# A decoder step on eight cores: another lead for each stage, a small operation later, and a shorter list of final waits

## The diff under test

`LEADS` replaces `LEAD`: the lead at which the first tile of a pair falls back in rank depends on the pair and on the stage in which that tile is (0: first FFN, 1: GLA, 2: second FFN, 3: keys and values, 4: third FFN, 5: attention, 6: last FFN). Three constants of the planner change: the span of time within which steps count as startable together (`TIE`), the weight of rank for ACT and DVE steps (`FAVOUR`), and the margin after a weight transfer for the sample tile's steps (`ROOM`). The small DVE operation `neg`, which negates four columns of the constants `c0` for the GLA gate, is put in at the prologue's end and not near its start. At the program's end SyncE waited for the final count of every semaphore of the program; now it waits for those of the output transfers only, and for all of these but the last pair's odd tile (`y1`) ahead of that tile's first store.

```diff
-LEAD = 24 * 2048
+LEADS = ((19, 24, 24, 19, 22, 27, 22), (24, 23, 24, 19, 24, 21, 21))
...
-    TIE = 0.15
-    FAVOUR = 0.02
-    ROOM = 1.5
+    TIE = 0.05
+    FAVOUR = 0.03
+    ROOM = 2
...
+        self.stage = [0] * 5
...
-        return (lambda: 10) if t % 2 else (lambda: 0 if self.prog[0] - self.prog[1] <= LEAD else 20)
+        if t % 2:
+            return lambda: 10
+        return lambda: 0 if self.prog[0] - self.prog[1] <= 2048 * LEADS[t // 2][self.stage[t]] else 20
...
         yield do(SP, ("c0",), 0.1, [], A_END * 512, sem="c0")
-        yield do(DVE, ("neg",), 0.1)
         yield do(PL, ("zk",), 2.4)
...
         yield do(SP, ("c4",), 0.1, [], 32768, sem="c4")
+        yield do(DVE, ("neg",), 0.1)
...
+    ends = [s for s in W.count if s.startswith(("y0", "y1", "ys", "ko", "vo", "vs", "stp", "sts"))]
     for name in W.order[SP]:
+        if name == ("y", 3, 0):
+            for s in ends:
+                if not s.startswith("y1"):
+                    w.wait_ge(sems[s], W.count[s])
         kinds[name[0]](*name[1:])
-    for s, total in W.count.items():
-        w.wait_ge(sems[s], total)
+    for s in ends:
+        w.wait_ge(sems[s], W.count[s])
```

More of the change, by code:

```diff
@@ L1078, in tile @@
         yield need(lambda: self.did("c4"))
+        self.stage[t] = 1
         yield from self.norm(t, "gla")
         yield from (self.gla_s() if t == SMP else self.gla(t))
+        self.stage[t] = 2
         yield from self.norm(t, "f1")
         yield from self.ffn(t, 1)
+        self.stage[t] = 3
         yield from self.tables(t, 0)
@@ L1086, in tile @@
         yield from self.kv(t)
+        self.stage[t] = 4
         self.apply(t, "f2")
         yield from self.ffn(t, 2)
+        self.stage[t] = 5
         yield from self.tables(t, 1)
@@ L1093, in tile @@
         yield from self.project(t)
+        self.stage[t] = 6
         yield from self.norm(t, "f3")
```

## What the kernel has to compute

```python
# prompt: 2048 tokens per core, from an empty state; samples: 4 x 8 tokens per core, with state and cache
for layer in range(2):
    x = x + 0.5 * swiglu_ffn(rmsnorm(x), w_in[layer, 0], w_out[layer, 0])   # 1024 -> 2 x 2688 -> 1024
    h = rmsnorm(x)
    y = gla_mixer(h) if layer == 0 else dilated_window_attention(rope(rmsnorm(h @ w_q)), k, v) @ w_o
    x = x + y
    x = x + 0.5 * swiglu_ffn(rmsnorm(x), w_in[layer, 1], w_out[layer, 1])
    if layer == 0:
        k, v = shared_kv(rmsnorm(x))       # read by the attention of layer 1
# returned: x of both groups, the GLA states, the new keys and values
```

## Baseline

| | before |
|---|---|
| median of the runs | 2324.28 us |
| the profiled execution: its own time, its span | 2319.17 us, 2317.6 us |
| spans of the eight cores | 2311.1 to 2317.6 us |
| granted TensorE clock, mean of each core | 0.993 to 0.996 |
| PE busy (matrix multiplications) | 2282.6 us, 98% |
| DVE, ACT, POOL busy | 1207.9, 1139.9, 319.4 us |
| PE busy in 0 to 30 us | 21.99 us |
| PE busy in 2280 to 2318 us | 30.17 us |
| chain that ended last: PE, DMA, DVE | 91%, 5%, 1% |
| stores of y from 2280 us on: issue to landing, median of 7 | 2.0 us |

### One profiled run, no edit

The page is one execution under the profiler, slowest core; times in us unless marked ns, Lnnn a source line. Parts: engine busy times, 40 slices in busy tenths (PEclk is TensorE's granted clock), DMA queues, the critical chain, the costliest instruction groups (busy, mean ns, idle before and its releaser), DMA issues.

```text
span 2317.6 us, 41690 instructions; the slowest of 8 cores (2311.1 to 2317.6 us)
## 1 busy us (share of the span) xinstructions
PE 2282.6 (98%) x14044; PEld 1088.1 (47%) x14044; DVE 1207.9 (52%) x2119; ACT 1139.9 (49%) x2176; POOL 319.4 (14%) x599
## 2 busy tenths in 40 slices
PE   8999999999999999999999999999999999999998
PEld 5444544554445444445444445445444444444443
DVE  4535664466435565356542545655753355745642
ACT  4535735645543463454652357356454335645451
POOL 2111111111111111110110111111111111011010
PEclk9999999999999999999999999999999999999999
DMA  9997898889988989887998999988999999598793
GB/s 179 177 170 141 151 157 143 137 140 161 155 151 140 183 139 170 158 149 152 169 169 175 160 173 151 148 140 147 161 165 161 157 165 171 102 162 151 138 162 85
DMA packets 101472, 357.17 MB, mean 154 GB/s; under 512 B 12400, under 2 KB 17552, under 8 KB 101136
## 3 DMA queue, kind: packets, MB, share of 16 engines
q0 software_dynamic: 84144, 326.25, 84.6%
q1 hardware_dynamic: 16832, 27.21, 3.8%
q10 hardware_dynamic: 288, 1.05, 0.1%
HBM read 663.17 MB, written 15.40 MB: 293 GB/s over the span
## 4 chain that ended last, share of the span: by engine, by line
PE 91%; DMA 5%; DVE 1%; issue 1%; ACT 0%; POOL 0%; SPq 0%; DVEq 0%; POOLq 0%; ACTq 0%
PE pst L1174 87%; DMA ring<-wfo 1%; DMA ring<-wgl 1%; DMA vp<-pb 1%; DMA sts<-ring 1%; PE pst L1232 1%; DVE h L1959 1%; DMA ring<-ck 1%; DMA ring<-wfi 1%; PE pst L1487 1%; DMA CF<-cfd 0%; PE pst L1496 0%; PE pst L1521 0%; ACT pb L1624 0%; PE pst L1349 0%
## 5 line engine op out<-in xcount | busy, mean ns | idle before, releaser
L1174 PE MATMUL pst<-h,ring 128*128 128x512 bf16 x6144 | 1376.0, 380 | 10.5 <-DVE h L1959 6.3
L1174 PEld LDWEIGHTS pst<-h,ring 128*128 128x128 bf16 x6144 | 589.6, 98 | 716.8 <-issue 38.0
L1174 PE MATMUL pst<-r,ring 128*128 128x512 bf16 x3136 | 707.2, 381 | 1.4 <-DVE r L1956 0.9
L1624 ACT ACTIVATE pb<-pb 128x512 f32<-128x512 f32 x856 | 533.6, 629 | 77.8 <-DVE pb L2045 17.4
L1624 ACT ACTIVATE pb<-pst 128x512 f32<-128x512 f32 (+1 forms) x472 | 278.2, 595 | 495.2 <-PE pst L1174 491.1
L1956 DVE TENSOR_TENSOR pb<-pb,pst 128x512 f32<-128x512 f32 x368 | 252.2, 686 | 458.7 <-ACT pb L1624 455.8
L1174 PEld LDWEIGHTS pst<-r,ring 128*128 128x128 bf16 x3136 | 302.7, 98 | 362.3 <-issue 9.0
L2306 POOL DMA_DIRECT2D ring<-wfi x336 | 177.6, 530 | 1030.4 <-PE pst L1174 968.8
L1624 ACT ACTIVATE h<-x 128x512 bf16<-128x512 f32 x188 | 116.7, 627 | 350.0 <-DVE x L1959 252.5
L1956 DVE TENSOR_TENSOR r<-pb,pst 128x512 bf16<-128x512 f32 x336 | 230.6, 686 | 46.8 <-DVE pb L1956 44.8
L1959 DVE SCALAR_TENSOR_TENSOR x<-pst,x 128x512 f32<-128x512 f32 x128 | 88.3, 690 | 192.9 <-PE pst L1174 192.8
(11 more groups left out here) (167 smaller groups left out, 1073.1 us busy)
## 6 DMA issues: line engine op xcount, KB each, us to landing
ring<-wfi POOLq DMA_DIRECT2D x336, 512.0 KB, 9.9
ring<-wfo POOLq DMA_DIRECT2D x128, 672.0 KB, 8.3
ring<-wgl POOLq DMA_DIRECT2D x64, 512.0 KB, 10.2
y_p<-x SPq DMA_DIRECT2D x32, 256.0 KB, 6.1
x<-xp SPq DMA_DIRECT2D x14, 512.0 KB, 7.2
ring<-wqd POOLq DMA_DIRECT2D x12, 512.0 KB, 14.2
ring<-wod POOLq DMA_DIRECT2D x16, 384.0 KB, 10.5
ring<-wkv POOLq DMA_DIRECT2D x8, 512.0 KB, 7.3
```

The lines of the kernel that those rows point to most:

```text
L1174: ins = e.matmul(out, lhsT=l, rhs=r, start=(start and i == 0), stop=(stop and i == last))
L1624: return e.activation(out=out, in_=in_, func=func, scale=scale, bias=bias)
```

## A guess before measuring

The prediction took TensorE, busy for 98% of the span, to bound the kernel. Gains of 3.5 (end), 0.7 (start) and 5 us (leads and planner constants) summed to about 9 us, 2315 us; it predicted 2314 us, 2302 to 2323.

## Timing with the edit

The kernel now needs 0.92% less time.

| | before | after |
|---|---|---|
| median of the runs | 2324.01 us | 2301.62 us |
| ratio, with its 95% interval | | 0.9908 [0.9894, 0.9922] |
| the profiled execution: own time, span | 2319.17 us, 2317.6 us | 2304.38 us, 2302.8 us |
| spans of the eight cores | 2311.1 to 2317.6 us | 2290.7 to 2302.8 us |
| granted TensorE clock, mean of each core | 0.993 to 0.996 | 0.996 to 0.998 |

Ratios and means over several runs leave out disturbed executions, of which one of the four before, with 2744.42 us, is an example.

The account below looks back on a forecast made before the run.

Parts of the forecast that it names:

- The bound: Whole span: TensorE is busy 98% of it, so reordering can take away no more than 35 us, 1.5%.
- The end: After the last store's issue: 2 to 3 us to the span's end instead of 6.2, gain about 3.5 us.
- The start: Prologue, negation ahead of DVE's squares: activations come hardly earlier than the constants; gain 0 to 1.5 us, say 0.7.
- The price of the new order: Between start and end, leads and planner constants: about 5 us gained, with a scatter of as much either way.
- The quarter: Share of some 19 us of TensorE's interior idle time expected back, about 5 us.
- The feared side: Interior: smaller leads join DVE-heavy stages or free weight buffers later, idle doubles to some 38 us, 2339 us; slower: chance 0.02.

## Afterwards

### Why the prediction came out too high

The outcome: 2324.01 to 2301.62 us, a ratio of 0.9908 [0.9894, 0.9922], or 21.4 us; the forecast was 2314 us with a range of 2302 to 2323. The main cause is the leads: with all of them put back to 24 and the rest of the change kept, the kernel gained 9.3 us in place of 21.4, so they are worth some 12 us. The two ends make 7.7 us when they alone are changed (0.9967 [0.9955, 0.998]). The three planner constants add 1.6 us to that, and gained 4.0 us when they alone were put into the kernel before. Of the leads, the first pair's are worth 8.6 us (with them alone back at 24, 12.8 us of the 21.4 are left), the last two leads of the second pair 5 to 6 us (5.3 us when they alone are set to 21; 5.6 us less gain when they alone are put back to 24). The parts overlap a little and each is known to about 3 us only, so the single figures add up to more than the whole.

- **The bound held as a number, not as a limit.** The prediction said that TensorE bounds the kernel and that reordering can take away no more than its 35 us of idle time. Some 21 us went, but not out of idle time alone: TensorE's busy time, which the prediction took as fixed by the number of multiplications, fell too, by 7.1 us as the mean of the six cores with complete records (2281.7 to 2274.6 us). That named waits were few was no sign that little was to be had: those for VectorE's normalized tiles fell from 10.7 to 1.8 us, 4.4 us of it at the start.
- **The end was right.** It said that SyncE works through a list of long satisfied semaphores after the last store, for 6.2 us, and that some 3.5 us of it would go. The time from the last store's issue to the end fell to 2.0 us on every core, a gain of 4.3 us, and the same with the order of the work otherwise left as it was. Subtracting the landing time (2.0 us) from the time to the end (6.2 us) in the trace was enough to see it.
- **The start was mis-sized.** It gave 0.7 us to the moved negation, since TensorE's first wait there was for ScalarE's square, 1.8 us. That was the wrong one of two waits: after the first square TensorE stood 4.4 us more for VectorE's squares. With the negation moved these began at 7.9 us; before, they stood behind it in VectorE's list while it waited for the constants until 12.97 us. The 4.4 us was quoted in the prediction's first paragraph as the longest wait and then not followed to its releaser. In that wait the granted clock fell as well: over the first 30 us of the slowest core it was 0.89, and 1.00 after. The first FFN unit came 3.7 us earlier. About 2 us of that reached the end with the ends changed alone (6.2 us of the mean core, less 4.3 at the end); on the slowest core TensorE then waited 1.9 us for weights, where it had waited for none.
- **The price of the new order is the step that failed.** "Of some 19 us interior idle I expect a quarter back, about 5 us": leads and constants together gave some 14 us (21.4 less the 7.7 of the ends). The idle time itself came out as forecast: from 30 us to TensorE's last multiplication it fell from 19.1 to 13.7 us, as the mean of six cores. What the sum put at nothing, since no multiplication is added or removed, is the busy time. It fell by 7.1 us, 3.3 us of it by the granted clock: 1.9 in the first 30 us and 2.2 in the second pair, with 0.9 the other way in the first pair. In the second pair idle time and lost clock together fell from 8.9 to 2.5 us, and its length by 9.5 us, so a part of the gain there is neither. One such place is seen: ahead of tile 3's last FFN the idle time was 1.6 us, but the next 21 multiplications came with VectorE's columns, at 0.29 us each and not 0.22, while counting as busy. In tile 3's attention 0.7 us of waiting came with a granted clock of 0.66 over 10 us, on the slowest core (1 - 0.66) x 9.15 = 3.1 us of TensorE's time. Where the rest of the busy time went is not shown, nor where the first pair's leads work; and the profiled executions differ by 18.8 us only, so some 3 us are in none of these figures.
- **The quarter was a guess where the trace had a place.** Tile 2's last FFN ran out of blocks as tile 3 reached its last norm, and a lead of 21 in place of 24 keeps some back. With that alone the second pair went from 1019.4 to 1013.9 us. That the idle time fell by 5.4 us, close to the guess, is luck.
- **The feared side did not come.** The smaller leads were to bring the VectorE-heavy stages together or to free weight buffers later. Waits for weights did grow, from 3.2 to 7.8 us on the slowest core, but by less than the 8.9 us by which the waits for normalized tiles fell.
- **The range** reached down to 2302 us, just above what was measured. The granted clock is in none of the prediction's terms, though the page of before shows 0.993 to 0.996.

### What to carry to other kernels

Where two streams fill each other's gaps, look at the last gap: find the stage where the leading stream runs out of work before the trailing one has passed its last norm or attention, and hold some of it back. Price a stall with what follows it, the granted clock and multiplications that trickle in behind it included, not by its idle time alone: busy time is not fixed by the number of multiplications. In an engine's list, a small operation that waits for a late transfer holds up all behind it, and a closing list of waits is time on the critical path if the last transfer lands sooner than the list is done.

### What the runs showed of the hardware

SyncE needed about 6 us for a list of waits that were nearly all long satisfied: the stores land 2.0 us after issue, and the span with the long list of 123 ran 6.2 to 6.3 us past the last issue, as the mean of the cores in each of the three profiled kernels that kept the list; with the short one it was 2.0 us in the other five.

Cores that run the same program differ by 8 to 20 us at the end of the first pair, and by 2 to 9 us in the length of the second, in the eight profiled executions. The time of the slowest core carries that scatter, which is why the mean of the cores tells small parts of a change apart sooner.
